# The second pass's down-projection as seven block products in place of eight

### What is the reference?

```python
D_MODEL, BATCH, SEQ = 1024, 8, 4096
D_FF = ((8 * D_MODEL // 3) + 127) // 128 * 128        # 2816

def conv_ffn(x, w_up, dw_w, dw_b, w_down):
    gate, val = jnp.split(x @ w_up, 2, axis=-1)
    gate = causal_dwconv(gate, dw_w, dw_b)            # width 3
    return (jax.nn.gelu(gate) * val) @ w_down

for i in range(2):
    mix = pool_conv_mixer(...) if i == 0 else chunked_rel_attention(...)
    x = layer_norm(DEEPNORM_ALPHA * x + mix, ln_mix_g[i], ln_mix_b[i])
    ffn = conv_ffn(x, ffn_w_up[i], ffn_dw_w[i], ffn_dw_b[i], ffn_w_down[i])
    gate = jax.nn.sigmoid(x @ ple_w_gate[i] + ple_b_gate[i])
    ple = gate * (p[i] @ ple_w_proj[i])
    x = layer_norm(DEEPNORM_ALPHA * x + ffn + ple, ln_ffn_g[i], ln_ffn_b[i])
```

### What was edited?

For pass D the tile's `gbuf` is cut into 2x2 blocks (256 tokens by 11 chunks) and the down weights into 2x2 blocks (11 chunks by 512 columns). Seven products of sums of such blocks replace the eight plain ones. The weight sums are formed once, in pass B, tiles 1 to 4 (up to three chunks a tile): SyncE loads four f32 quadrants of a chunk, VectorE makes five sums and ScalarE two plain casts, and SyncE stores them to `wcs` (7 x 11 x 512 columns, bf16), which pass D loads in ten ring blocks a tile where it loaded six. The six blocks of the down weights of D are no longer converted. VectorE makes five sums of `gbuf` blocks a tile and adds each product to one or two quadrants of `R`. Products m6 and m7 accumulate on the banks of m3 and m1 after those have been added once. The exponentials of the attention bias are spread otherwise over B's tiles, since the new buffers share their SBUF. In the last tile m7 runs by rows and the normalisation of the four token blocks is split over VectorE, ScalarE and GpSimd.

The diff, cut to its core (left out: allocations, counters, the ring orders of D with ten blocks for six, the last tile's normalisation on GpSimd and the order of the last stores; the unchanged loads around them are the same):

```diff
@@ -29,7 +29,17 @@
 LAYER = {"B": 0, "D": 1}
 OUT_AT = {"B": 5, "D": 9}
-SHORT = tuple(w + DN + h * 3 + 2 for w in (W_B, W_D) for h in range(2))
+SHORT = tuple(W_B + DN + h * 3 + 2 for h in range(2))
+W_S, NSUM, HK = 60, 10, 11
+PRODUCTS = ("m3", "m4", "m2", "m6", "m1", "m5", "m7")
+ONTO = {"m6": "m3", "m7": "m1"}
+SUMS = {"m2": 0, "m6": 1, "m1": 2, "m5": 3, "m7": 4}
+ADDS = {"m3": ((0, 1, 1),), "m4": ((0, 0, 1), (1, 0, 1)), "m2": ((1, 0, 1), (1, 1, -1)), "m6": ((1, 1, 1),),
+        "m1": ((1, 1, 1),), "m5": ((0, 0, -1), (0, 1, 1)), "m7": ((0, 0, 1),)}
+BEFORE = {("m5", 1): ("m3", 0), ("m5", 0): ("m4", 0), ("m2", 0): ("m4", 1), ("m6", 0): ("m2", 1), ("m1", 0): ("m6", 0),
+          ("m7", 0): ("m5", 0)}
+LAST_ADD = {(0, 0): ("m7", 0), (0, 1): ("m5", 1), (1, 0): ("m2", 0), (1, 1): ("m1", 0)}
...
@@ -447,6 +476,45 @@
                     pe.matmul(ps[b], lhsT=poolw[:, g * 128:(g + 1) * 128], rhs=dbuf[:, g, :], start=True,
                               stop=True).then_inc(B.full[b], 1)
+            def seven_products(t):
+                LS, banks = {}, {}
+                def block(c):
+                    if c // 8 not in LS:
+                        LS[c // 8] = acquire(W_S + c // 8)
+                    return slot(LS[c // 8])
+                for m, nm in enumerate(PRODUCTS):
+                    if nm in ONTO:
+                        bs = banks[ONTO[nm]]
+                        for i in range(2):
+                            b, n = B.take_at(("D", t, nm, i), bs[i])
+                            pe.wait_ge(B.free[b], n)
+                    else:
+                        bs = [open_bank(("D", t, nm, i), R8) for i in range(2)]
+                    banks[nm] = bs
+                    if nm in SUMS:
+                        pe.wait_ge(*gsum_dve.at((t, nm)))
+                    by_rows = nm == "m7" and t == NT - 1
+                    for j, i in [(j, i) for i in range(2) for j in range(HK)] if by_rows else [(j, i) for j in range(HK) for i in range(2)]:
+                        c = m * HK + j
+                        w = block(c)
+                        if nm == "m3":
+                            g = gbuf[:, j, i * 128:i * 128 + 128]
+                        elif nm == "m4":
+                            g = gbuf[:, HK + j, 256 + i * 128:384 + i * 128]
+                        else:
+                            g = gsum[SUMS[nm]][:, j, i * 128:i * 128 + 128]
+                        mm = pe.matmul(ps[bs[i]], lhsT=g, rhs=w[:, c % 8 * 512:c % 8 * 512 + 512], start=j == 0 and nm not in ONTO,
+                                       stop=j == HK - 1, skip_group_check=True)
+                        if j == HK - 1:
+                            mm.then_inc(B.full[bs[i]], 1)
+                        elif c % 8 == 7 and i == 1:
+                            mm.then_inc(*dn_pe.up((t, "c", c // 8)))
+                            table["rel", LS[c // 8]] = ("dn", t, "c", c // 8)
+                release(LS[NSUM - 1], ("D", t, "m7", 1))
             def ffn(s, t):
                 w0, n = FFN_OF[s], nxb(s, t)
@@ -480,16 +548,8 @@
                                           rhs=wp[:, kc, h * 512:h * 512 + 512], start=kc == 0, stop=kc == 1)
                         i.then_inc(B.full[b], 1)
                 pe.wait_ge(*B.emptied((s, t, "v", NFF - 1)))
-                if s == "D" and t == NT - 1:
-                    Ls = [acquire(w0 + DN + i) for i in range(6)]
-                    for tb in range(4):
-                        for h in range(2):
-                            b = open_bank((s, t, "z", tb, h), R8)
-                            for j in range(NFF):
-                                i = pe.matmul(ps[b], lhsT=gbuf[:, j, tb * 128:tb * 128 + 128],
-                                              rhs=slot(Ls[h * 3 + j // 8])[:, j % 8 * 512:j % 8 * 512 + 512], start=j == 0,
-                                              stop=j == NFF - 1)
-                            i.then_inc(B.full[b], 1)
+                if s == "D":
+                    seven_products(t)
                     return
                 for h in range(2):
                     bs = [open_bank((s, t, "z", tb, h), R8) for tb in range(4)]
...
+                if s == "B":
+                    plain_quadrants(t, 2)
+            def plain_quadrants(t, k):
+                if k >= len(combos(t)):
+                    return
+                u = combos(t)[k]
+                act.wait_ge(*quad_land.at((u, 3)))
+                if u:
+                    act.wait_ge(*combo_back.at(u - 1))
+                for o, q in ((2, 0), (5, 3)):
+                    i = act.activation(out=combo[:, o, :], in_=quad[:, q, :], func=AF.Identity, bias=zero[:, :])
+                i.then_inc(*combo_act.up(u))
...
@@ -941,11 +1023,57 @@
                     i = dve.tensor_tensor(out=R[tb][:, cols], in0=R[tb][:, cols], in1=ps[b], op=ALU.add)
                 i.then_inc(B.free[b], 1)
+            def added(t, nm, i, k):
+                return B.emptied(("D", t, nm, i)) if k == len(ADDS[nm]) - 1 else za_dve.at((t, nm, i, k))
+            def fast_add(t, nm, i):
+                b, n = B.of(("D", t, nm, i))
+                dve.wait_ge(B.full[b], n + 1)
+                for k, (half, h, sign) in enumerate(ADDS[nm]):
+                    tb, cols = half * 2 + i, slice(h * 512, h * 512 + 512)
+                    if (nm, k) in BEFORE:
+                        nm0, k0 = BEFORE[nm, k]
+                        dve.wait_ge(*added(t, nm0, i, k0))
+                    else:
+                        dve.wait_ge(*ple_pool.at(("D", t, tb * 2 + h)))
+                    v = dve.tensor_tensor(out=R[tb][:, cols], in0=R[tb][:, cols], in1=ps[b], op=ALU.add if sign > 0 else ALU.subtract)
+                    v.then_inc(*((B.free[b], 1) if k == len(ADDS[nm]) - 1 else za_dve.up((t, nm, i, k))))
+            def gate_sum(t, nm):
+                a11, a12 = gbuf[:, 0:HK, 0:256], gbuf[:, HK:2 * HK, 0:256]
+                a21, a22 = gbuf[:, 0:HK, 256:512], gbuf[:, HK:2 * HK, 256:512]
+                x, y, op = {"m2": (a21, a22, ALU.add), "m6": (a21, a11, ALU.subtract), "m1": (a11, a22, ALU.add),
+                            "m5": (a11, a12, ALU.add), "m7": (a12, a22, ALU.subtract)}[nm]
+                dve.wait_ge(*B.emptied(("D", t, "v", NFF - 1)))
+                if t:
+                    dve.wait_ge(*B.filled(("D", t - 1, nm, 1)))
+                dve.tensor_tensor(out=gsum[SUMS[nm]][:, :, :], in0=x, in1=y, op=op).then_inc(*gsum_dve.up((t, nm)))
+            def combo_sum(t, k, e):
+                if k >= len(combos(t)):
+                    return
+                u = combos(t)[k]
+                if e == 0:
+                    dve.wait_ge(*quad_land.at((u, 3)))
+                    if u:
+                        dve.wait_ge(*combo_back.at(u - 1))
+                o, x, y, op = ((0, 1, 3, ALU.subtract), (1, 2, 0, ALU.subtract), (3, 0, 1, ALU.add), (4, 0, 3, ALU.add),
+                               (6, 2, 3, ALU.add))[e]
+                v = dve.tensor_tensor(out=combo[:, o, :], in0=quad[:, x, :], in1=quad[:, y, :], op=op)
+                if e == 4:
+                    v.then_inc(*combo_dve.up(u))
             def z_moments(s, t, tb, h):
-                dve.wait_ge(*B.emptied((s, t, "z", tb, h)))
+                if s == "D":
+                    nm, k = LAST_ADD[tb // 2, h]
+                    dve.wait_ge(*added(t, nm, tb % 2, k))
+                else:
+                    dve.wait_ge(*B.emptied((s, t, "z", tb, h)))
                 dve.bn_stats(out=bst[tb][:, h * 6:h * 6 + 6], in_=R[tb][:, h * 512:h * 512 + 512]).then_inc(*bn_dve.up((s, t, tb, h)))
-                if h == 1:
-                    dve.wait_ge(*bn_dve.at((s, t, tb, 1)))
+                if h == (0 if s == "D" and tb < 2 else 1):
+                    dve.wait_ge(*bn_dve.at((s, t, tb, h)))
                     dve.bn_aggr(out=mv[tb][:, :], in_=bst[tb][:, :]).then_inc(*bn_dve.up((s, t, tb, "v")))
...
@@ -1136,18 +1268,45 @@
                     if k:
                         gate_out(k - 1)
                 gate_out(7)
-                if s == "D" and t == NT - 1:
-                    for tb in range(4):
-                        for h in range(2):
-                            z_half(s, t, tb, h)
-                            z_moments(s, t, tb, h)
-                            if tb and h == 0:
-                                z_center(s, t, tb - 1)
-                                z_scale(s, t, tb - 1)
+                if s == "D":
+                    gate_sum(t, "m2")
+                    gate_sum(t, "m6")
+                    for i in range(2):
+                        fast_add(t, "m3", i)
+                    gate_sum(t, "m1")
+                    for i in range(2):
+                        fast_add(t, "m4", i)
+                    gate_sum(t, "m5")
+                    for i in range(2):
+                        fast_add(t, "m2", i)
+                        z_moments(s, t, 2 + i, 0)
+                    gate_sum(t, "m7")
```

(148 more changed lines are left out.)

2 lines of the change are left out of this document (1 added, 1 removed).

### What did one profiled run look like?

One profiled execution on the slowest core, in us unless ns is written; L12 is line 12 of the kernel. 1 busy time (PEld: TensorE's weight loads), 2 busy tenths in 40 slices (PEclk: granted clock), 3 DMA queues, 4 the chain that ended last, 5 costly groups with the idle time before them and its releaser, 6 DMA issues.

```text
span 3229.0 us, 58941 instructions; the slowest of 8 cores (3212.1 to 3229.0 us)
## 1 busy us (share of the span) xinstructions
PE 3166.0 (98%) x18958; PEld 1453.3 (45%) x18958; DVE 2176.7 (67%) x3520; ACT 1432.2 (44%) x2188; POOL 679.8 (21%) x774
## 2 busy tenths in 40 slices
PE   7999999999999999999999999999999999999998
PEld 3444444444444444444455454444444444444443
DVE  4778784856648567474588888888557476485575
ACT  4556542423324334242777777763223232242331
POOL 5665702122021220221000000002121120211212
PEclk9999999999999999999999999999999999999999
DMA  8889988789798997796555555459456355464561
GB/s 148 169 172 182 185 212 258 208 197 234 188 252 215 206 239 217 220 215 176 177 167 171 174 184 176 156 177 317 162 167 221 128 179 185 165 215 133 177 206 63
DMA packets 210378, 612.87 MB, mean 190 GB/s; under 512 B 112144, under 2 KB 112400, under 8 KB 167824
## 3 DMA queue, kind: packets, MB, share of 16 engines
q1 hardware_dynamic: 202608, 541.81, 53.3%
q0 software_dynamic: 7472, 67.29, 16.0%
HBM read 558.88 MB, written 138.94 MB: 216 GB/s over the span
## 4 chain that ended last, share of the span: by engine, by line
PE 89%; DVE 4%; issue 3%; DMA 2%; ACT 1%; SPq 1%; DVEq 0%; POOL 0%; ACTq 0%; POOLq 0%
PE psb L335 37%; PE psb L501 18%; PE psb L520 12%; PE psb L343 11%; PE psb L434 2%; PE psb L479 2%; DMA ring<-wc 1%; PE psb L489 1%; PE psb L615 1%; PE psb L620 1%; PE psb L387 1%; PE psb L660 1%; SPq L1481 1%; PE psb L666 1%; DMA ring<-wsrc 1%
## 5 line engine op out<-in xcount | busy, mean ns | idle before, releaser
L335 PE MATMUL psb<-xb,ring 128*128 128x512 bf16 x6368 | 1383.6, 380 | 7.8 <-DMA ring<-wc 5.0
L335 PEld LDWEIGHTS psb<-xb,ring 128*128 128x128 bf16 x6368 | 623.4, 98 | 763.0 <-issue 15.7
L825 ACT ACTIVATE cb<-psb,zero,vec 128x512 f32<-128x512 f32 x352 | 273.0, 775 | 848.9 <-PE psb L335 846.1
L501 PE MATMUL psb<-ring,gbuf 128*128 128x512 bf16 x2640 | 572.2, 379 | 0.4 <-DVE ple L1131 0.4
L501 PEld LDWEIGHTS psb<-ring,gbuf 128*128 128x128 bf16 x2640 | 258.2, 98 | 312.4 <-issue 1.6
L941 DVE TENSOR_TENSOR R<-R,psb 128x512 f32<-128x512 f32 x128 | 83.2, 679 | 462.7 <-PE psb L501 445.7
L896 ACT ACTIVATE Pt<-psb,zero 128x1024 bf16<-128x1024 f32 (+3 forms) x312 | 329.5, 1078 | 65.1 <-PE psb L620 63.2
L817 ACT ACTIVATE ge<-cb,vec 128x512 f32<-128x512 f32 x352 | 253.3, 720 | 226.2 <-DVE cb L1069 225.8
L1332 POOL TENSOR_TENSOR rs<-mv,epst 128x1 f32<-128x1 f32 x128 | 39.3, 307 | 1484.1 <-DVE mv L949 1484.1
L1363 POOL TENSOR_TENSOR R<-R,alpha_t 128x1024 f32<-128x1024 f32 x64 | 149.3, 2354 | 761.4 <-DMA R<-res 761.4
L1066 DVE SCALAR_TENSOR_TENSOR cb<-psb,vec,cb 128x511 f32<-128x511 f32 x352 | 263.8, 749 | 48.5 <-ACT gh L829 15.7
(11 more groups left out here) (130 smaller groups left out, 3245.1 us busy)
## 6 DMA issues: line engine op xcount, KB each, us to landing
ring<-wc SPq DMA_DIRECT2D x304, 1024.0 KB, 7.0
res<-R SPq DMA_DIRECT2D x96, 512.0 KB, 8.5
R<-res SPq DMA_DIRECT2D x96, 512.0 KB, 11.3
wc<-wsrc POOLq DMA_DIRECT2D x44, 1024.0 KB, 16.1
zrow<-zn SPq DMA_DIRECT2D x96, 256.0 KB, 9.6
ring<-wc SPq DMA_DIRECT2D x32, 768.0 KB, 16.0
X<-xN SPq DMA_DIRECT2D x32, 512.0 KB, 17.5
out<-R SPq DMA_DIRECT2D x31, 512.0 KB, 3.5
```

The lines of the kernel that those rows point to most:

```text
L335: i = pe.matmul(ps[b], lhsT=w[:, kc * 512 + col:kc * 512 + col + 128], rhs=src[:, kc, :], start=kc == 0, stop=kc == 7)
L501: i = pe.matmul(ps[bs[tb]], lhsT=gbuf[:, j, tb * 128:tb * 128 + 128], rhs=slot(L)[:, j8 * 512:j8 * 512 + 512], start=j == 0, stop=j == NFF ...
L825: act.activation(out=cb[j % 3][:, :], in_=ps[b], func=AF.Identity, bias=zero[:, :], scale=vcol(dw, 2 * NFF + j)).then_inc(*c_act.up((s, t, ...
```

### What were the times without the change?

| | |
|---|---|
| time, median of 3 runs | 3568.32 us (3384.91 to 3806.18) |
| the profiled execution's own time | 3230.52 us |
| its span on the slowest core | 3229.0 us (cores 3212.1 to 3229.0) |
| granted TensorE clock, mean of a core | 0.997 to 0.999 |
| busy share: PE, DVE, ACT, POOL | 98%, 67%, 44%, 21% |
| the chain that ended last | PE 89%, DVE 4%, issue 3%, DMA 2% |
| DMA | 612.87 MB, mean 190 GB/s |
| HBM read, written | 558.88 MB, 138.94 MB |

### What was predicted before the run?

TensorE was taken to bound the kernel in pass D's down-projection. Saving 38 us, less 3 in B and 1 in the tail, gave 34 us (1.1%); with the earlier runs' spread, 3520 us was predicted, range 3190 to 3640.

### Faster or slower?

New time over old: 0.995, so faster.

The changed kernel takes 3210.17 us (median; 3206.40 us at its lowest), and its ratio to the kernel before is 0.995, with a 95% interval of 0.9940 to 0.9961: 0.5% faster, where about 1.1% had been forecast. In some executions of either kernel the cores of one die are granted a lower clock and the time is longer (3818.09 us once for the changed kernel, with 0.81 to 0.82 on those cores), so the ratio uses the undisturbed executions alone, in which the kernel before takes 3225 to 3231 us.

The account below looks back on a forecast made before the run.

Parts of the forecast that it names:

- Fewer matmuls, 38 us: Pass D's down-projection: seven products need 154 matmuls, not 176, saving 4.8 us a tile, 38 us over eight tiles.
- VectorE's added sums and adds fit beside the products: Pass D: 12 more adds (about 8 us) and five sums (9 us) a tile; some 28 us fit in 33 us.
- Ten ring blocks in 33 us in D: Pass D: loads want up to 300 GB/s against 173 moved before; six slots filled ahead cover most of it.
- The preparation in B, charged with 3 us: Pass B: 55 weight sums and SyncE's waits between ring loads may stall TensorE, costing 3 us.
- The way to the other side: SyncE's stores delay B's ring loads and D's ring runs dry: 96 us lost, 60 us slower; over 2% slower had 0.09.
- The tail: After the last matmul: the last 9 us stay, or grow by 1 us.
- The time itself, 3520 us: Whole kernel: the earlier timed median less 1.1% and some of its excess, range 3190 to 3640 us.
- the prediction's own sum: Whole kernel: 38 - 3 - 1, 34 us less, 1.1% of 3229 us.

Follow-up runs that it names:

- the first three runs: Timed runs of the kernel before, without the change; they spread from 3385 to 3806 us, though the profiled one took 3230 us.

### Why was the prediction right on the gain and wrong on its price?

The main cause of the measured outcome: the seven products took 37.7 us off the slowest core in pass D, and 14.1 us of that were lost again in pass B and 5.2 us behind the last matmul. In B the transfers that prepare the weight sums crowd the DMA engines, and blocks of the weight ring come late. With the whole preparation left out the kernel took 0.9902 of the time before; with the whole preparation but an eighth of its bytes, 0.9904; with all of it, 0.995. So the bytes are needed for the loss; how they make the ring late is shown in part only (below).

- Fewer matmuls, 38 us: right. A tile of D fell from 131.2 to 126.5 us on every core, seven times, and the stretch up to the end of the first one by 4.4 us (3.6 to 5.0 on the cores).
- VectorE's added sums and adds fit beside the products: right. TensorE's group of products that read these sums has 0.0 us of idle time. The sums take 1.61 us beside a quiet GpSimd, 1.8 had been estimated.
- Ten ring blocks in 33 us in D are covered by the six slots filled ahead: right. TensorE waits for none of them in D.
- The preparation in B, charged with 3 us: this is the step that failed. It cost 14.1 us on the slowest core (loss in B 8.5 before, 22.6 after), and 20.5 us on core 1, which had lost nothing. The prediction looked at VectorE and at SyncE's waits and never summed the bytes of the stretch. The engines had been busy 85% of a 100 us stretch there; the change put in up to three chunks a tile, each with 1.0 MB read and 0.9 MB written, and made it 99%. Over the whole pass the engines of core 7 were no busier (0.87 of the time before, 0.85 after), since six conversions had gone away; but these had stood one in each of tiles 2 to 7, and the new transfers stand in tiles 1 to 4, where the engines now moved 132.9 MB in place of 112.6. With the conversions moved out of the crowded tiles, and the bytes of the pass unchanged, the worst loss was 14.2 us in the one execution that was profiled.
- The way to the other side, 96 us of loss by SyncE's stores waiting for VectorE and by a dry ring in D: the ring in D never ran dry, and B lost time as it said, 14.1 us. The wait and the place in SyncE's order take part, but not alone. In the longest wait of the changed kernel the late block had been issued 9.9 us ahead of its use, where it was 30.8 before, and took 15.0 us to land. With an eighth of the bytes the same order left 15.5 us, the block landed in 8.6, and nothing was lost. With all bytes and the preparation's transfers issued by GpSimd this wait was gone, but others came, up to 6.0 us, and the slower cores still lost 19 to 20 us. How much of the loss is order and how much is slow landing was not parted further. Nor was it shown whether the DMA engines or the memory behind them are short: with the engines busy all the time they moved 246 GB/s in one stretch of 5 us and 401 in another.
- The tail, "stay, or grow by 1 us": mis-sized. It was read as 9 us, from a window that began after the last matmul; it was 10.8 us and grew to 16.0. The old order finished three of four token blocks before the last matmul; the products finish two of the four only with the last product, and VectorE is still normalising a third then. With the last tile done the old way the tail was 10.3 us, the tile 4.7 us longer, and the ratio again 0.995: the seven products gain nothing in the last tile.
- The time itself, 3520 us, leaned on the first three runs, 3385 to 3806 us; the changed kernel takes 3210 us. That this lies within 3190 to 3640 says nothing for the mechanism, as the range was made wide for those runs. By the prediction's own sum the kernel would take 34 us less, and it takes 16 us less.

A ring block that comes late costs more than its wait. In the longest one TensorE idled 5.3 us and then ran 16 matmuls in a 5 us window, where 25 is the rate, with the granted clock at 0.65 in that window, a mean between its two levels (1.2 and 2.4 GHz). Over 100 us 40 matmuls were missing, 8.6 us at 0.216 us each, for 6.5 us of gaps.

### What carries over to other kernels?

Work moved off the bottleneck has to be paid for in transfers as well as in engine time: sum the bytes stage by stage, against the DMA share of those very windows and not the kernel's mean, and place them where the share is low (in pass C of this kernel it is 0.59; that was not tried). Look also at how long ahead of its use a load leaves its queue, since a wait or a slow issue in front of it takes from that lead. Where the metric is the slowest core, a stage near full DMA share costs by the worse core of a pair. And count the gain of a last tile from the last result it releases, since a form that finishes its outputs later gives its saving back in the tail.

### What did the hardware show that had not been expected?

The two cores of a pair don't share a shortage evenly. In the changed kernel one core of every pair loses 20.6 to 22.6 us in pass B and the other 6.0 to 7.2 us, and which one is slower changes from execution to execution. Already in the kernel before one of a pair loses 4 to 9 us and the other none. The Trainium skill, "HBM Reference", section "Specifications (TRN2)", says that the two cores of a pair share the bandwidth of one HBM domain. The pattern agrees with that; no run here had the other core of a pair idle, so it isn't shown.

VectorE is slower beside GpSimd. The pass over 1024 f32 elements with a scalar and a row takes 2.43 us while GpSimd adds a row (2.35 us), and 1.28 us alone. The two sums of gate blocks took 4.86 us together beside GpSimd's adds, and the next one 1.61 us without them. Of the 40 such sums in pass D on that core, the 24 without a longer GpSimd instruction beside them took 1.61 to 1.62 us, and the 16 others 1.95 to 2.69.
